# One-hot rows of a gate matrix: made and scaled by ScalarE as distance and relu, with a higher pace of gathered rows in two stages

## The chip, the cores and the metric

The kernel runs on one core of a Trainium2 chip. The metric is the device time of one launch in microseconds (us). Engines are named as in the profile: PE (TensorE, matmuls), DVE (VectorE), ACT (ScalarE), POOL (GpSimd) and SP (SyncE, which issues transfers).

## The reference, cut to what matters

Two layers work on 640 tokens of width 1024. Each layer ends in a mixer of 128 x 128 single-neuron experts ("PEER"). Per token and head, two lists of 128 scores give 16 candidates each, and the best 16 of their 256 sums are kept with a softmax gate:

```python
s1, i1 = lax.top_k(s[:, :, 0], PEER_TOPK)
s2, i2 = lax.top_k(s[:, :, 1], PEER_TOPK)
cand = s1[..., :, None] + s2[..., None, :]          # 16 x 16 per head
sc, pos = lax.top_k(cand, PEER_TOPK)
eidx = take_along_axis(i1[..., :, None] * N_KEYS + i2[..., None, :], pos)
gate = jax.nn.softmax(sc, axis=-1)
a = gelu(einsum('td,tkd->tk', xi, u_tab[ei]))       # 128 picks per token
y = einsum('tk,tkd->td', gi * a, v_tab[ei])
```

An expert's number is 128 x its row index + its column index, so the 128 picks of one token can be written as a 128 x 128 matrix of gates.

## The kernel before, in words

The mixer of a layer treats the five tiles of 128 tokens in two ways.

- **Two gathered tiles.** For each pick p (256 in all) POOL gathers 128 rows of `u` (`u_gather`, L1306) and later 128 rows of `v` (`v_gather`, L1310), 0.524 MB each. DVE multiplies a `u` row with the token's activations (`meet`, L1610) and adds a weighted `v` row (`add_row`, L1628). How far this has come at each step is set by `pace(i)`; `rows_by` follows `picks_by` by 14 picks and a step. ACT takes a gelu of eight dots at a time (`activate`, L1486).
- **Three dense tiles.** All 128 x 128 experts are run through. Step i (of 128) takes one tile of 128 experts: SP loads it in four transfers, DVE transposes it (`turn(i+2)`, L1601, two slots), PE multiplies it with the 384 tokens (`dots_of(i)`, L1370, 16 matmul instructions), ACT takes the gelu (L1446) and issues a store to DRAM (L1451). Then 128 steps of a second part load tiles of `v`, the stored activations and the gate matrices back; DVE multiplies gates in (`weigh`, L1635), and PE sums (L1417, 12 matmul instructions per tile, 48 per four tiles).

The gate matrices are made during the 128 steps of the first part, which are four stages of 32. In stage 0 DVE picks the best 16 of the gathered tiles' last heads; in stages 1 to 3 one dense tile's choice is decoded at the start (`decode`, steps 0 to 2 of the stage), turned by PE (`turn_choice`) and copied out of PSUM by ACT (`choice_out`, L1458). Then 16 groups of eight tokens follow, one at most in each step (`groups_at`): over 26 steps in stages 1 and 2, over 20 in stage 3. Written with X for a step with a group, the two orders are

```
stages 1, 2:  X.XX.X.XX.XX.X.XX.X.XX.XX
stage 3:      XXXX.XXXX.XXXX.XXXX
```

A group that belongs to step s goes through the engines so:

- DVE, step s: `one_hot` makes `hot_j` (L1590) and `hot_i` (L1592), each [128, 8, 128], by comparing an index with the column numbers.
- ACT, step s+1, behind `gelu(s+1)` and its store: `apply_gate` (L1465) multiplies `hot_i` by the gate, one activation for each token, in place.
- PE, step s+2, behind `dots_of(s+2)`: `place_gates` (L1387) waits for `gated` and for the `gates_out` of the group before, then makes eight 128 x 128 products (16 instructions).
- ACT, step s+3, ahead of `gelu(s+3)`: `gates_out` (L1475) copies the two halves from PSUM; behind every second group it issues a store.

Each engine runs its own instructions strictly in the order written; `hot_i` and `hot_j` have two slots, the PSUM banks of `dots_of` four, those of `place_gates` one per half.

Of the kernel before, what the change touches and what calls it, by code (L numbers as in the profile page):

```python
# [19 lines left out]
P = 128  # L20
# [1041 lines left out]
HOT = 8  # L1062
# [64 lines left out]
def pace(i):  # L1127

    stage, r = divmod(i, STAGE)
    if i < 0:  # L1130
        return FIRST_PICKS if i == -1 else 0
    if stage == 0:
        return 12 + 9 * (r + 1) // 8
    if stage in (1, 2):
        return 48 + 16 * (stage - 1) + (r + 1) // 2
    if stage == 3:
        return 80 + 9 * (r + 1) // 8
    return 116 + 6 * (i - STEPS + 1) // 5


def picks_by(i):
# [14 lines left out]
def peer(nc, s, m, a, l):  # L1156
# [66 lines left out]
    place = take(2 * H * TOPK)  # L1223
    pair = take(2 * H * TOPK).rearrange("p (s k) -> p s k", s=2)
    gate = take(H * TOPK).rearrange("p (h k) -> p h k", h=H)
    exp_sum = take(H)
    iota = take(P)
    chosen = take(3 * P).rearrange("p (s t) -> p s t", s=3)
    index = m.small[:, 0:256].bitcast(U32)
    own_gate = take(2 * P)  # L1230
    row_f = place[:, 0:P]
# [12 lines left out]

    with phase(nc, f"q_full q_out s_full s_out keys_full keys_out w_landed*2 late_landed*2 u_landed*{U_SLOTS} u_ready dots_full "
                   f"gelu_done act_stored*{ACT_SLOTS} iota_made chain_v soft_ready exp_ready decoded choice_full "
                   "choice_out hot_ready gated gates_full gates_out gates_stored*2 dotted gelu_ready weight_ready "
                   "dve_added v_landed*4 w_in_landed*2 g_landed*2 weighed tile_done") as (block, S):
        @block.sync
        def _(sp):  # L1250
# [83 lines left out]
        @block.tensor  # L1334
        def _(pe):
            def project(c, late):
                n, at = c // 4, c + CHUNKS * late
                if late:
                    pe.wait_ge(S.late_landed[n % 2], 64 * (n // 2 + 1))
                elif n < 2:  # L1340
                    m.early.wait(pe, n)
                else:
                    pe.wait_ge(S.w_landed[n % 2], 64)
                if at >= 2:
                    pe.wait_ge(S.q_out, at - 1)
                first, end = (N0, N) if late else (0, N0)
                w = late_slots[n % 2] if late else slots[n % 2]
                for k in range(KD):
                    mm = pe.matmul(m.ps[:, c % 2, 0:end - first], w[:, k, c % 4 * P:(c % 4 + 1) * P],  # L1349
                                   m.hT[:, k, first:end], start=(k == 0), stop=(k == KD - 1))  # L1350
                mm.then_inc(S.q_full, 1)

            def score(c, late):
                at = c + CHUNKS * late
                pe.wait_ge(S.q_out, at + 1)
                if at == 0:
                    pe.wait_ge(S.keys_out, 4)
                if at >= 2:
                    pe.wait_ge(S.s_out, at - 1)
                for t in range(DENSE if late else GATHERED):  # L1360
                    mm = pe.matmul(m.ps[:, 2 + c % 2, t * P:(t + 1) * P], q_cur[:, c % 2, t * P:(t + 1) * P], keysT[:, c],
                                   start=True, stop=True)
                mm.then_inc(S.s_full, 1)

            def dots_of(i):
                pe.wait_ge(S.u_ready, i + 1)
                if i >= 4:
                    pe.wait_ge(S.gelu_done, i - 3)
                for k in range(KD):
                    mm = pe.matmul(m.ps[:, i % 4, 0:ND], u_turned[:, i % 2, k], m.hT[:, k, N0:N], start=(k == 0),  # L1370
                                   stop=(k == KD - 1))
                mm.then_inc(S.dots_full, 1)

            def turn_choice(t):
                pe.wait_ge(S.decoded, GATHERED + t + 1)
                for c, part in enumerate((pair[:, 0], pair[:, 1], gate.rearrange("p h k -> p (h k)"))):
                    mm = pe.transpose(m.ps[:, 4, c * P:(c + 1) * P], part, m.ident[:])
                mm.then_inc(S.choice_full, 1)

            def place_gates(n):  # L1380
                pe.wait_ge(S.gated, n + 1)
                for half in range(2):
                    if n >= 1:
                        pe.wait_ge(S.gates_out, 2 * n + half - 1)
                    for c in range(4):
                        tok = 4 * half + c
                        mm = pe.matmul(m.ps[:, 6 + half, c * P:(c + 1) * P], hot_j[:, n % 2, tok], hot_i[:, n % 2, tok],  # L1387
                                       start=True, stop=True)
                    mm.then_inc(S.gates_full, 1)

            m.early.wait(pe, 2)
            for g in range(4):
                for i in range(4):
                    mm = pe.transpose(m.ps[:, 4 + g, i * P:(i + 1) * P], keys[:, 4 * g + i], m.ident[:])
                mm.then_inc(S.keys_full, 1)
            for at in range(2 * CHUNKS):
                project(at % CHUNKS, at // CHUNKS)
                if at >= 1:
                    score((at - 1) % CHUNKS, (at - 1) // CHUNKS)
            score(CHUNKS - 1, 1)  # L1400
            pe.wait_ge(S.s_out, 2 * CHUNKS)
            for i in range(STEPS):
                dots_of(i)
                if decode_at(i - 2) is not None and decode_at(i - 2)[1] == 2:
                    turn_choice(decode_at(i - 2)[0])
                for n in groups_at(i - 2):
                    place_gates(n)

            pe.wait_ge(S.gelu_done, TILES)
            pe.wait_ge(S.choice_out, DENSE)  # L1410
            for k in range(TILES):
                pe.wait_ge(S.weighed, k + 1)
                v = k // VBLOCK
                pe.wait_ge(S.v_landed[v % V_SLOTS], 16 * (v // V_SLOTS + 1))
                for o in range(2 * DENSE):
                    t, half = divmod(o, 2)
                    mm = pe.matmul(m.ps[:, o, :], w_in[k // ABLOCK % 2][:, k % ABLOCK, t * P:(t + 1) * P],  # L1417
                                   v_in[v % V_SLOTS][:, k % VBLOCK, half * 512:(half + 1) * 512], start=(k == 0),
                                   stop=(k == TILES - 1))
                mm.then_inc(S.tile_done, 1)  # L1420

        @block.scalar
        def _(act):
# [30 lines left out]
            def choice_out(t):  # L1454
                act.wait_ge(S.choice_full, t + 1)
                if t >= 1:
                    act.wait_ge(S.hot_ready, GROUPS * t)
                nc.scalar.activation(chosen, m.ps[:, 4, 0:3 * P].rearrange("p (s t) -> p s t", s=3), ACT.Copy)\  # L1458
                    .then_inc(S.choice_out, 1)

            def apply_gate(n):
                act.wait_ge(S.hot_ready, n + 1)
                for tok in range(HOT):
                    one, at = hot_i[:, n % 2, tok], n % GROUPS * HOT + tok
                    e = nc.scalar.activation(one, one, ACT.Copy, scale=chosen[:, 2, at:at + 1])  # L1465
                e.then_inc(S.gated, 1)

            def gates_out(n):
# [31 lines left out]
            for i in range(LAST):  # L1500
                if i < STEPS:
                    for n in groups_at(i - 3):
                        gates_out(n)
                    gelu(i)
                    store_acts(i)
                    if decode_at(i) is not None and decode_at(i)[1] == 0:
                        softmax(GATHERED + decode_at(i)[0])
                    if decode_at(i - 3) is not None and decode_at(i - 3)[1] == 2:
                        choice_out(decode_at(i - 3)[0])
                    for n in groups_at(i - 1):  # L1510
                        apply_gate(n)
                for half in halves_by(i - 1):
                    activate(half)

        @block.vector
        def _(dve):
# [65 lines left out]
            def one_hot(n):  # L1582
                t = n // GROUPS
                dve.wait_ge(S.choice_out, t + 1)
                if n >= 2:
                    dve.wait_ge(S.gates_full, 2 * (n - 1))
                grid = [P, HOT, P]
                toks = slice(n % GROUPS * HOT, (n % GROUPS + 1) * HOT)
                axis = iota.unsqueeze(1).to_broadcast(grid)
                c(dve.tensor_tensor(hot_j[:, n % 2], chosen[:, 1, toks].unsqueeze(2).to_broadcast(grid), axis,  # L1590
                                    ALU.is_equal))
                dve.tensor_tensor(hot_i[:, n % 2], chosen[:, 0, toks].unsqueeze(2).to_broadcast(grid), axis,  # L1592
                                  ALU.is_equal).then_inc(S.hot_ready, 1)

            def turn(i):
# [608 lines left out]
```

## Time and profile before

| | |
|---|---|
| time, median of 3 runs | 4857.65 us (4847.53 to 4859.39) |
| time of the profiled execution | 4848.87 us |
| its span | 4847.0 us |
| PE busy | 4338.9 us (90%) |
| DVE busy | 3063.9 us (63%) |
| ACT busy | 920.8 us (19%) |
| POOL busy | 1396.0 us (29%) |

The shares are averages over stages with different limits. The mixer's first part runs from about 1018 to 1819 us in the first layer and from about 3290 to 4096 us in the second; the second part runs to about 2543 and 4817 us.

### The profile page before, as it was taken

The page shows a single profiled execution, that of the slowest core. Times are in us where ns is not written, and L with a number is a line of the kernel's source. Part 1 is how long each engine was busy: PE and PEld are TensorE (multiplying, and loading weights), DVE is VectorE, ACT ScalarE, POOL GpSimd, SP SyncE. Part 2 cuts the span into 40 slices and gives each one's busy share as a digit, 9 for nine tenths or more (in the row PEclk, how much of TensorE's full clock was granted, in tenths as well). Part 3 has the DMA queues.
Part 4 walks back from the last instruction along what each step waited for, and adds up shares of the span by engine and source line. Part 5 has one row for each costly group of instructions (what it writes and reads, how often), then busy time and mean ns, then how long its engine had stood idle before and what let it go on. Part 6 is the DMA issues. An engine that isn't in the chain of part 4 may idle for free. (4 is left out here: it accounts for less than half of the span.)

```text
span 4847.0 us, 44244 instructions
## 1 busy us (share of the span) xinstructions
PE 4338.9 (90%) x14942; PEld 2440.8 (50%) x14942; DVE 3063.9 (63%) x5509; ACT 920.8 (19%) x1966; POOL 1396.0 (29%) x1300
## 2 busy tenths in 40 slices
PE   7997668988999998999997799798899999999997
PEld 2545564745566563444443444564466655444443
DVE  2004673789989876566552444488898987566565
ACT  1002221111334450000001143110143543000000
POOL 0001630124111244454430332022311134454452
PEclk9999878999999999999998889899999999999998
DMA  4117014679888899999972400658988999999996
GB/s 165 70 35 214 12 40 99 149 210 322 229 236 245 267 353 390 382 392 383 391 293 83 130 1 18 143 144 244 288 245 227 257 284 368 389 386 391 384 391 225
DMA packets 639152, 1147.92 MB, mean 237 GB/s; under 512 B 53540, under 2 KB 425380, under 8 KB 632648
## 3 DMA queue, kind: packets, MB, share of 16 engines
q1 hardware_dynamic: 445040, 507.40, 34.9%
q0 software_dynamic: 148032, 537.01, 31.5%
q10 hardware_dynamic: 45856, 100.69, 5.7%
q8 instruction: 120, 1.97, 0.2%
q14 instruction: 104, 0.85, 0.1%
HBM read 1040.78 MB, written 104.14 MB: 236 GB/s over the span
## 5 line engine op out<-in xcount | busy, mean ns | idle before, releaser
L1370 PE MATMUL ps<-hT,arena 128*128 128x384 f32 x4096 | 1377.8, 495 | 121.1 <-DVE arena L1601 120.6
L1370 PEld LDWEIGHTS ps<-hT,arena 128*128 128x128 f32 x4096 | 780.0, 193 | 666.3 <-DVE arena L1601 115.5
L1310 POOL DMA_INDIRECT arena<-in_peer_v,small x512 | 548.4, 1071 | 1444.8 <-DVE mod_shift L1628 1354.0
L1306 POOL DMA_INDIRECT arena<-in_peer_u,small x512 | 592.0, 1156 | 796.2 <-DVE tail L1610 454.3
L1417 PE MATMUL ps<-arena 128*128 128x512 f32 x1536 | 695.3, 614 | 92.2 <-DMA arena<-in_peer_v 92.2
L1417 PE MATMUL ps<-arena,mod_scale 128*128 128x512 f32 x1536 | 664.4, 592 | 0.0
L1628 DVE SCALAR_TENSOR_TENSOR mod_shift<-arena,tail,mod_shift 128x1024 f32<-128x1024 f32 x508 | 651.8, 1283 | 12.1 <-DVE h L1573 1.0
L1610 DVE CUSTOM_DVE_ANT_0 arena<-arena,h 128x1024 f32<-128x1024 f32 x512 | 617.3, 1215 | 15.5 <-DMA arena<-in_peer_u,small 12.6
L1417 PEld LDWEIGHTS ps<-arena 128*128 128x128 f32 x1536 | 301.0, 198 | 484.8 <-issue 482.9
L1417 PEld LDWEIGHTS ps<-arena,mod_scale 128*128 128x128 f32 x1536 | 291.8, 190 | 367.4 <-issue 366.9
L1601 DVE STREAM_TRANSPOSE arena<-arena 128x1024 f32<-128x1024 f32 x256 | 317.7, 1241 | 166.5 <-PE ps L1370 124.3
L1635 DVE TENSOR_TENSOR arena<-arena 128x384 f32<-128x384 f32 x128 | 71.2, 557 | 540.4 <-DMA arena<-act_rows 540.4
L1446 ACT ACTIVATE arena<-ps 128x384 f32<-128x384 f32 x256 | 125.4, 490 | 978.2 <-PE ps L1370 978.2
L1349 PE MATMUL ps<-hT,arena 128*128 128x256 f32 (+1 forms) x1024 | 291.4, 439 | 10.0 <-DMA arena<-in_peer_w_q 10.0
L1486 ACT ACTIVATE tail<-tail 128x8 f32<-128x8 f32 x64 | 13.3, 207 | 1341.0 <-DVE tail L1610 1336.5
L1465 ACT ACTIVATE arena<-arena,h 128x128 f32<-128x128 f32 x768 | 234.9, 388 | 38.8 <-ACT arena L1446 38.8
L1349 PEld LDWEIGHTS ps<-hT,arena 128*128 128x128 f32 x1024 | 193.7, 194 | 82.9 <-DMA arena<-in_peer_w_q 10.4
L542 PE MATMUL ps<-hT,arena 128*128 128x512 f32 x384 | 198.5, 599 | 2.2 <-PEq L70 2.2
L1387 PEld LDWEIGHTS ps<-arena,mod_scale 128*128 128x128 f32 x1536 | 186.6, 192 | 25.4
L1475 ACT ACTIVATE arena<-ps 128x512 f32<-128x512 f32 x192 | 185.7, 1064 | 16.8 <-PE ps L1387 16.8
L1387 PE MATMUL ps<-arena,mod_scale 128*128 128x128 f32 x1536 | 187.0, 275 | 0.0
L251 PE MATMUL ps<-hT,silu_c 128*2 128x128 f32 x1152 | 138.3, 281 | 42.8 <-DMA hT<-in_w_mod 42.2
(270 smaller groups left out, 3929.6 us busy)
## 6 DMA issues: line engine op xcount, KB each, us to landing
arena<-in_peer_u SPq DMA_DIRECT2D x1024, 128.0 KB, 5.5
arena<-in_peer_v SPq DMA_DIRECT2D x128, 1024.0 KB, 12.3
act_rows<-arena ACTq DMA_DIRECT2D x256, 192.0 KB, 5.2
gate_rows<-arena ACTq DMA_DIRECT2D x48, 1024.0 KB, 7.7
arena<-gate_rows SPq DMA_DIRECT2D x32, 1536.0 KB, 40.6
hT<-in_w_mod SPq DMA_DIRECT2D x144, 256.0 KB, 3.7
arena<-in_peer_w_q SPq DMA_DIRECT2D x64, 512.0 KB, 14.9
arena<-act_rows SPq DMA_DIRECT2D x32, 768.0 KB, 20.3
```

Source lines behind the costliest of these rows:

```text
L542: pe.matmul(m.ps[:, b, :], lhsT, m.hT[:, k, 0:512], start=first, stop=end)
L1306: pool.indirect_dma_start(u_rows[:, p % U_ROWS], None, u_table, at).then_inc(m.u_landed[p % U_ROWS], 16)
L1310: pool.indirect_dma_start(v_rows[:, p % V_ROWS], None, v_table, at).then_inc(m.v_landed[p % V_ROWS], 16)
L1349: mm = pe.matmul(m.ps[:, c % 2, 0:end - first], w[:, k, c % 4 * P:(c % 4 + 1) * P], m.hT[:, k, first:end], start=(k == 0), stop=(k == KD - 1))
L1370: mm = pe.matmul(m.ps[:, i % 4, 0:ND], u_turned[:, i % 2, k], m.hT[:, k, N0:N], start=(k == 0), stop=(k == KD - 1))
L1387: mm = pe.matmul(m.ps[:, 6 + half, c * P:(c + 1) * P], hot_j[:, n % 2, tok], hot_i[:, n % 2, tok], start=True, stop=True)
L1417: mm = pe.matmul(m.ps[:, o, :], w_in[k // ABLOCK % 2][:, k % ABLOCK, t * P:(t + 1) * P], v_in[v % V_SLOTS][:, k % VBLOCK, half * 512:(half ...
L1465: e = nc.scalar.activation(one, one, ACT.Copy, scale=chosen[:, 2, at:at + 1])
L1475: nc.scalar.activation(gates[:, g % 2, :, at:at + 4].rearrange("p i t -> p t i"), m.ps[:, 6 + half, :].rearrange("p (t i) -> p t i", t=4), ...
L1601: dve.transpose(u_turned[:, i % 2].rearrange("p c (m a) -> p m c a", m=4), u_raw[:, i % U_SLOTS].rearrange("p m (c b) -> p m c b", b=32)). ...
L1610: dve.tensor_tensor_reduce(row, row, m.h[:, p // P], 1.0, 0.0, ALU.mult, ALU.add, dots[:, half % 2, j:j + 1]).then_inc(S.dotted, 1)
L1628: dve.scalar_tensor_tensor(y, row, by, y, ALU.mult, ALU.add).then_inc(S.dve_added, 1)
```

## The change

- `pace`: in stages 1 and 2 three picks in four steps instead of two, so that 16 more of the 256 picks are done when the second part begins; later values move up by 16.
- DVE makes only `hot_j`. ACT makes the gated `hot_i`: for each of eight tokens first |column number - index| (Abs with a bias for each partition), then, when all eight are done, relu(gate - gate x distance) in place (Relu with a scale and a bias for each partition).
- `choice_out` copies four parts in three activations, two of them with the sign turned.
- PE waits for `hot_ready` besides `gated`; DVE's wait between its two comparisons goes.

```diff
@@ pace
     if stage in (1, 2):
-        return 48 + 16 * (stage - 1) + (r + 1) // 2
+        return 48 + 24 * (stage - 1) + 3 * (r + 1) // 4
     if stage == 3:
-        return 80 + 9 * (r + 1) // 8
-    return 116 + 6 * (i - STEPS + 1) // 5
+        return 96 + 9 * (r + 1) // 8
+    return 132 + 6 * (i - STEPS + 1) // 5
@@ peer
-    exp_sum = take(H)
+    exp_sum = m.tail[:, 48:48 + H]
-    chosen = take(3 * P).rearrange("p (s t) -> p s t", s=3)
+    chosen = take(4 * P).rearrange("p (s t) -> p s t", s=4)
@@ place_gates
                 pe.wait_ge(S.gated, n + 1)
+                pe.wait_ge(S.hot_ready, n + 1)
@@ choice_out
+                    act.wait_ge(S.gated, GROUPS * t)
-                nc.scalar.activation(chosen, m.ps[:, 4, 0:3 * P].rearrange("p (s t) -> p s t", s=3), ACT.Copy)\
+                nc.scalar.activation(chosen[:, 0], m.ps[:, 4, 0:P], ACT.Copy, scale=-1.0)
+                nc.scalar.activation(chosen[:, 3], m.ps[:, 4, 2 * P:3 * P], ACT.Copy, scale=-1.0)
+                nc.scalar.activation(chosen[:, 1:3], m.ps[:, 4, P:3 * P].rearrange("p (s t) -> p s t", s=2), ACT.Copy)\
                     .then_inc(S.choice_out, 1)
-            def apply_gate(n):
-                act.wait_ge(S.hot_ready, n + 1)
+            def gated_hot(n):
+                if n % GROUPS == 0:
+                    act.wait_ge(S.choice_out, n // GROUPS + 1)
+                if n >= 2:
+                    act.wait_ge(S.gates_full, 2 * (n - 1))
+                for tok in range(HOT):
+                    at = n % GROUPS * HOT + tok
+                    nc.scalar.activation(hot_i[:, n % 2, tok], iota, ACT.Abs, bias=chosen[:, 0, at:at + 1])\
+                        .then_inc(S.distance, 1)
+                act.wait_ge(S.distance, HOT * (n + 1))
                 for tok in range(HOT):
                     one, at = hot_i[:, n % 2, tok], n % GROUPS * HOT + tok
-                    e = nc.scalar.activation(one, one, ACT.Copy, scale=chosen[:, 2, at:at + 1])
+                    e = nc.scalar.activation(one, one, ACT.Relu, scale=chosen[:, 3, at:at + 1],
+                                             bias=chosen[:, 2, at:at + 1])
                 e.then_inc(S.gated, 1)
@@ one_hot
-                c(dve.tensor_tensor(hot_j[:, n % 2], chosen[:, 1, toks].unsqueeze(2).to_broadcast(grid), axis,
-                                    ALU.is_equal))
-                dve.tensor_tensor(hot_i[:, n % 2], chosen[:, 0, toks].unsqueeze(2).to_broadcast(grid), axis,
+                dve.tensor_tensor(hot_j[:, n % 2], chosen[:, 1, toks].unsqueeze(2).to_broadcast(grid), axis,
                                   ALU.is_equal).then_inc(S.hot_ready, 1)
```

## Rows read from the trace of the kernel before

**Rows 1.** Stretches: busy us (instructions) by engine, PE clock, DMA share, GB/s.
```profile
1466.50:1610.20 143.70, 143.70 (x595) 94.95 (x594) 129.45 (x250) 72.31 (x164) 22.06 (x24) 1.00 0.88 253
1671.90:1819.20 147.30, 146.79 (x620) 97.69 (x618) 119.09 (x129) 78.41 (x180) 61.36 (x52) 1.00 1.04 348
1820.00:2545.00 725.00, 676.77 (x1536) 296.52 (x1536) 427.64 (x598) 3.76 (x18) 330.81 (x289) 0.97 0.99 372
```

**Rows 2.** Timeline in stage 2: start us, us, engine, line, what, [idle before <-releaser].
```profile
1492.00 0.49 ACT L1446 ACTIVATE arena<-ps 128x384 f32<-128x384 f32 x1 [4.02 <-PE ps L1370]
1492.52 0.33 ACTq L1451 DMA_DIRECT2D act_rows<-arena  x1
1492.89 2.45 ACT L1465 ACTIVATE arena<-arena,h 128x128 f32<-128x128 f32 x8 [0.40 <-ACT arena L1446]
...
1496.96 1.95 PE L1387 MATMUL ps<-arena,mod_scale 128*128 128x128 f32 x16
1497.16 0.49 ACT L1446 ACTIVATE arena<-ps 128x384 f32<-128x384 f32 x1 [1.82 <-PE ps L1370]
...
1498.74 10.49 PE L1370 MATMUL ps<-hT,arena 128*128 128x384 f32 x32
...
1504.11 0.49 ACT L1446 ACTIVATE arena<-ps 128x384 f32<-128x384 f32 x1 [4.09 <-PE ps L1370]
```

**Rows 3.** ACT's timeline in a run of groups of stage 3.
```profile
1679.30 2.45 ACT L1465 ACTIVATE arena<-arena,h 128x128 f32<-128x128 f32 x8 [0.40 <-ACT arena L1446]
1681.65 1.94 ACT L1475 ACTIVATE arena<-ps 128x512 f32<-128x512 f32 x2
...
1685.35 0.49 ACT L1446 ACTIVATE arena<-ps 128x384 f32<-128x384 f32 x1 [1.76 <-PE ps L1370]
```

**Rows 4.** ACT's groups, whole run: count | busy us, mean ns | idle before.
```profile
L1440 ACT ACT_TABLE_LOAD x8 | 10.3, 1283 | 2.4 <-ACT arena L1446 2.3
...
L2107 ACT ACTIVATE arena<-ps,small 128x128 f32<-128x128 f32 x16 | 5.9, 367 | 15.7 <-DVE small L2066 8.3 <-DVE small L2063 7.4
...
L2120 ACT ACTIVATE arena<-ps 128x128 f32<-128x128 f32 x16 | 4.3, 266 | 0.2 <-PE ps L2000 0.2
```

**Rows 5.** DVE's groups in the first stretch of rows 1 (stage 2).
```profile
L1592 DVE TENSOR_TENSOR arena<-h 128x1024 f32<-128x1024 f32 x15 | 18.4, 1225 | 0.5
...
L1628 DVE SCALAR_TENSOR_TENSOR mod_shift<-arena,tail,mod_shift 128x1024 f32<-128x1024 f32 x12 | 15.3, 1273 | 0.2
L1610 DVE CUSTOM_DVE_ANT_0 arena<-arena,h 128x1024 f32<-128x1024 f32 x12 | 14.6, 1220 | 0.2
```

**Rows 6.** Timeline at the start of stage 1.
```profile
1204.22 1.25 DVE L1601 STREAM_TRANSPOSE arena<-arena 128x1024 f32<-128x1024 f32 x1 [4.34 <-DMA arena<-in_peer_u]
...
1205.52 10.59 PE L1370 MATMUL ps<-hT,arena 128*128 128x384 f32 x32 [2.08 <-DVE arena L1601]
...
1236.19 1.24 DVE L1601 STREAM_TRANSPOSE arena<-arena 128x1024 f32<-128x1024 f32 x1
...
1241.35 20.81 PE L1370 MATMUL ps<-hT,arena 128*128 128x384 f32 x64
```

**Rows 7.** PE's timeline in the last quarter of the second part, first layer.
```profile
2371.20 20.84 PE L1417 MATMUL ps<-arena 128*128 128x512 f32 x48 [1.80 <-DMA arena<-in_peer_v]
...
2416.56 23.69 PE L1417 MATMUL ps<-arena 128*128 128x512 f32 x48 [3.92 <-DMA arena<-in_peer_v]
2440.09 20.76 PE L1417 MATMUL ps<-arena,mod_scale 128*128 128x512 f32 x48
```

**Rows 8.** PE's waits in the second part, first layer: us, times, longest.
```profile
PE ps L1417 <- DMA arena<-in_peer_v: 47.8, 12, 12.3
```

**Rows 9.** PE's timeline in stage 0.
```profile
1122.18 8.21 PE L1370 MATMUL ps<-hT,arena 128*128 128x384 f32 x20 [2.60 <-DVE arena L1601]
```

**Rows 10.** Stretches around two waits of PE, columns as in rows 1.
```profile
1122.00:1125.00 3.00, 2.81 (x5) 1.59 (x6) 2.79 (x11) 0.00 (x0) 2.30 (x3) 0.50 1.03 304
2371.00:2395.00 24.00, 23.80 (x56) 10.67 (x57) 23.73 (x34) 0.21 (x1) 17.28 (x16) 1.00 1.03 392
```

More of the change, by code:

```diff
@@ L1246, in peer @@
                    f"gelu_done act_stored*{ACT_SLOTS} iota_made chain_v soft_ready exp_ready decoded choice_full "
-                   "choice_out hot_ready gated gates_full gates_out gates_stored*2 dotted gelu_ready weight_ready "
+                   "choice_out hot_ready distance gated gates_full gates_out gates_stored*2 dotted gelu_ready weight_ready "
                    "dve_added v_landed*4 w_in_landed*2 g_landed*2 weighed tile_done") as (block, S):
@@ L1510, in _ @@
                     for n in groups_at(i - 1):
-                        apply_gate(n)
+                        gated_hot(n)
                 for half in halves_by(i - 1):
```

## The prediction, as it was put on record

> **What bounds the kernel now.** I read the stretches by stage first, then the timeline of a single step, then the groups of the engines that the edit touches, and last the waits of the second part. In the steady part of stage 2 PE is busy for all of its 143.70 us and DVE for 129.45; in stage 3 it is 146.79 of 147.30 against 119.09 [rows 1]. PE sets the time there, and DVE, though loaded to 90%, follows. ACT looks free with 72.31 us, but its share says nothing about when its results are wanted, which the timeline shows. Between two gelus lie 5.16 us for a step without a group (1492.00 to 1497.16) and 6.95 for one with a group (to 1504.11); the difference, 1.79, is PE's 16 small matmuls [rows 2]. These are PE's own lengths: 32 instructions of `dots_of` take 10.49 in one piece [rows 2]. In the second part the transfer engines are taken for 0.99 of the time, and PE waits 47.8 us a layer for `v` tiles [rows 1, 8].
>
> So two questions decide. Does less work on DVE help where DVE only follows? And is ACT's doubled work ready when PE, which runs in order, comes to `place_gates`?
>
> **DVE: one comparison less, more picks.** In stage 2's stretch 15 comparisons of L1592 go, 18.4 us. The 23 steps take on 0.25 more picks each, 5.75, at 1.22 for the product and 1.27 for the sum [rows 5], 14.3 us. DVE's load goes from 129.4 to about 125 of 143.7, stays under PE's, and nothing follows from it. If its load were above PE's the surplus would show as waits of PE for L1601. In the 20 group steps of stage 3 DVE only gets freer. At a stage's start one more pick falls due behind the transposes that PE waits for; the next transposed tile was ready at 1237.43 and PE began on it at 1241.35 [rows 6], so 3.9 us cover the 1.2. DVE's part is costed at nothing.
>
> **ACT: the new batch.** Now eight activations take 2.45 from the first start to the last end [rows 2]. The Abs batch has the same shape and, like the old one, one operand for each partition: 2.45. Then ACT waits for its own last result; the nearest such hand-over is from gelu's end at 1492.49 to the store issued on it at 1492.52, 0.03 [rows 2]. The Relu batch has two such operands. No row shows an activation with two. The nearest price is that of the one bias operand of L2107, 367 ns against 266 for L2120 with none, both 128x128 from PSUM [rows 4]: 0.10. I take 2.45 + 8 x 0.10 = 3.26. The batch is then G = 2.45 + 0.03 + 3.26 = 5.74 instead of 2.45. Below, the second operand costs nothing: G = 4.93. Above, the hand-over costs what stands idle ahead of L1465 now, 0.40 [rows 2]: G = 6.11.
>
> The Trainium skill, "ScalarE: Activation LUTs", section "What ACT_TABLE_LOAD costs", gives 93 ns for each pointer operand and the same 93 as the overlap of neighbours; by it, as an estimate, the Relu batch takes 3.2 and the loss below falls by some 6 us (0.06 for each of 96 groups). No row of the trace before shows two operands. The same page's "Rules for kernel authors" speaks against the edit: relu and multiplication belong on VectorE.
>
> **First group of a run.** A group behind an empty step is the tightest case. Gelu began at 1492.00, the batch at 1492.89, and it was done at 1495.34; PE's first small matmul came at 1496.96 [rows 2]. With G = 5.74 the batch ends at 1498.63. PE restarts 0.05 behind its releaser (1205.47 to 1205.52), and a restarted stretch lasts 0.10 longer (10.59 against 10.49) [rows 2, 6]. The group so ends 1498.63 + 0.05 + 0.10 - 1496.96 = **1.82 us** later than now. The old slack hid growth up to G = 3.92. All that stands behind on PE, the next `dots_of` first, moves with it, and DVE, which waits for `dots_of`, too; nothing in these stages can give it back.
>
> **Second of a run.** Let E be the end of the first batch. PE would begin the second group at E + 0.05 + 0.10 + 6.95 = E + 7.10. ACT goes on with a gelu that is already due: 0.49, the gap of 0.40, and 5.74; then it copies out the first group. Neighbours overlap by 0.10 (1681.75 to 1681.65) [rows 3], twice: the copies begin at E + 6.43. Since two of them take 1.94 [rows 3], I allow 1.07 to the first half's end: E + 7.50. PE needs that half empty, because the products of both groups go to the same bank: E + 7.65, or **0.55** late.
>
> **Third and fourth.** Here ACT alone sets the pace: copies 1.94 less the overlap of 0.10, gelu and gap 0.89, batch 5.74, less about 0.1 of overlap, together 8.4, and 0.36 more behind every second group for its store. Against PE's 6.95 that is 1.45 and 1.8, together **3.25**.
>
> **The sum.** The order of groups gives 10 runs in each of stages 1 and 2, six of them pairs: 10 x 1.82 + 6 x 0.55 = 21.5, twice 43.0. Stage 3 has four runs of four: 4 x (1.82 + 0.55 + 3.25) = 22.5. A layer loses 65.5, both 131. With G = 4.93 the terms are 1.01, nothing and 1.6: 30.7 a layer, 61 in all. With 6.11 each of the 48 groups adds 0.37: 167 in all.
>
> `choice_out` takes three activations for one, under 1 us, at a point where ACT idles for a gelu [rows 2] and the first batch comes a step later: nothing, or with the cover gone 1 us for each of six. PE's second wait, for `hot_ready`, is two steps old when it is reached. Each Abs's increment is not costed. Below nothing there is no room: ACT does strictly more for each group.
>
> **The second part.** 16 picks fewer, 32 gathers of 0.524 MB, 16.8 MB a layer. They run at 6 in 5 steps, so the gathers end 13 tiles earlier. PE's last waits for `v` come at 2371 (1.80) and 2416 (3.92); from 2440.09 on it runs without one, 48 instructions in 20.76 [rows 7]. The earlier end moves this quiet stretch forward by 13 x 5.15 = 67 us, to about 2373, and takes the wait at 2416 away, with the slow stretch behind it (23.69 against 20.76, 2.93): 6.85 a layer, **13.7** in all. Below, none of it; above, the wait at 2371 as well, 17.
>
> **Total.** From the profiled execution's own 4848.87: + 131 - 13.7 = **4966 us**. The median of the runs lies 8.8 above that execution, which is inside the spread of the forecast. The bounds are 4848.87 + 61 - 17 = 4893 and 4848.87 + 167 = 5016.
>
> **Rivals.**
>
> *The second part pays it back.* Its transfers are saturated [rows 1], so 16.8 MB less at 372 GB/s could be worth 45 us a layer instead of 6.85, if the waits along its whole length shrank. What PE can get back is 47.8 less the longest, 12.3, at its start [rows 8], and the slow stretches. Against: the gathers keep their rate per tile and only stop sooner. Time: 4848.87 + 131 - 90 = 4890. Together with the cheap Relu (61) it would be 4820, faster; the point from which that decides is a gain in the second part above ACT's loss.
>
> *ACT's work stays hidden.* If a run of eight took under 1.95 us, G would stay under 3.92 and PE would wait for no batch; the time would be 4848.87 - 13.7 = 4835. For it speaks that ACT idles half of these stages; against it the 2.45 of the same shape.
>
> *The clock falls.* A wait of 2.60 in stage 0 came with clock 0.50, the lower of the two levels (1.2 GHz) [rows 9, 10], and its 20 instructions took 8.21 where 20/32 of 10.33, and 0.16 for the last one's end, make 6.6: 1.6 lost. The wait of 1.80 at 2371 left it at 1.00 [rows 7, 10]. If every wait of 1.4 us or more (24 first groups and 8 later ones in each layer) cost 1.6 more, 102 us come on top: 5068. The Trainium skill, "TensorE: Matmul & The Clock Gate", section on the second failure mode, says that frequent short pauses between groups of matmuls make the clock swing; the row of 1.80 does not show it, but there the pauses are rare.
>
> *A table load in each batch.* ACT's function tables are loaded 1.28 us at a time [rows 4]; now Copy and Gelu alternate without one. If Abs or Relu needed another, two for each of 96 groups would add 246 us. I give it 1 in 50.
>
> **Chances.** The forecast, a loss of 61 to 167 on ACT and the small gain behind: 0.76. The second part pays back: 0.10, of which 0.02 end faster. Hidden: 0.04. Clock: 0.08. Tables: 0.02. The range 4890 to 5016 holds the first two but for the faster end. A measurement here can't tell less than about 0.3% from no change. Slower by more than that: 0.92; within it: 0.03; faster: 0.05.
>
> **What would show it.** After the change, L1387 on PE should wait for ACT (L1479 or thereabouts, the Relu) some 24 times a layer by near 1.5 us or more, where now it never waits; a group step should be 8.8 long behind an empty one, 7.5 as second of a pair; eight Abs should take 2.45 and eight Relu near 3.3; ACT's idle time ahead of gelu should nearly vanish in stage 3; DVE should be less busy than PE throughout. Steps of 5.16 and 6.95 as before would make the prediction wrong, and so would a second part shorter by 30 us or more.

## The result, and the profile after

The changed kernel takes 4946.00 us (median of 4, 4942.83 to 4954.36) against 4857.62 before (median of 4). The ratio over the runs is 1.0189, 95% interval 1.0170 to 1.0208; that of the two medians is 1.0182. The forecast was 4966, slower. The profiled execution has a span of 4943.2, so 96.2 more than before.

The steady part of stage 2, stage 3 and the second part, first layer, answer to [rows 1]; busy us and instructions by engine, then PE clock, DMA share and GB/s:

```profile
1492.00:1654.10 162.10, 147.36 (x595) 93.85 (x594) 125.71 (x253) 115.42 (x278) 37.10 (x36) 1.00 0.89 261
1717.80:1885.90 168.10, 150.90 (x624) 96.88 (x622) 100.36 (x112) 124.18 (x300) 51.10 (x52) 1.00 0.98 314
1886.00:2597.00 711.00, 671.78 (x1536) 294.51 (x1536) 389.02 (x548) 3.34 (x16) 296.34 (x257) 0.98 0.95 353
```

The 143.70 us of stage 2 have become 162.10 with the same 595 matmul instructions, and the 147.30 of stage 3 are 168.10 (624 instructions against 620). PE no longer fills either, ACT has gone from 72 to 115 and from 78 to 124, and the clock stays at 1.00. DVE is at 125.71, as worked out (about 125). Who kept PE waiting is in the view of waits over stage 2 and over stage 3 (us in total, times, longest); before the change PE waited for no engine in the two stretches of [rows 1]:

```profile
PE ps L1388 <- ACT arena L1478: 15.0, 10, 1.5
PE ps L1388 <- ACT arena L1489: 1.3, 5, 0.4
```
```profile
PE ps L1388 <- ACT arena L1489: 12.2, 12, 1.8
PE ps L1388 <- ACT arena L1478: 6.0, 4, 1.5
```

L1388 is `place_gates`, L1478 the Relu, L1489 `gates_out`. Ten waits for the Relu in stage 2 are the ten runs of groups, and four in stage 3 are its four runs. In the runs of four the rest waits for the copies that stand behind the next batch on ACT. There ACT goes from one piece of work to the next with no idle time over 0.5 us, and the steps get longer for it (compare [rows 3]):

```profile
1762.30 1.90 ACT L1489 ACTIVATE arena<-ps 128x512 f32<-128x512 f32 x2
1764.00 0.52 ACT L1447 ACTIVATE arena<-ps 128x384 f32<-128x384 f32 x1
...
1764.96 2.45 ACT L1473 ACTIVATE arena<-h 128x128 f32<-128x128 f32 x8 [0.44 <-PE ps L1388]
1767.45 3.19 ACT L1478 ACTIVATE arena<-arena,h 128x128 f32<-128x128 f32 x8
1770.54 1.92 ACT L1489 ACTIVATE arena<-ps 128x512 f32<-128x512 f32 x2
...
1772.92 0.49 ACT L1447 ACTIVATE arena<-ps 128x384 f32<-128x384 f32 x1 [0.46 <-ACT arena L1489]
```

From gelu to gelu this group takes 8.92, where a group took 6.95. ACT's timeline of one pair, to be laid beside [rows 2]:

```profile
1499.85 2.45 ACT L1473 ACTIVATE arena<-h 128x128 f32<-128x128 f32 x8 [0.40 <-ACT arena L1447]
1502.33 3.19 ACT L1478 ACTIVATE arena<-arena,h 128x128 f32<-128x128 f32 x8
1505.42 0.47 ACT L1447 ACTIVATE arena<-ps 128x384 f32<-128x384 f32 x1
...
1506.29 2.45 ACT L1473 ACTIVATE arena<-h 128x128 f32<-128x128 f32 x8 [0.41 <-ACT arena L1447]
1508.77 3.19 ACT L1478 ACTIVATE arena<-arena,h 128x128 f32<-128x128 f32 x8
1511.87 1.90 ACT L1489 ACTIVATE arena<-ps 128x512 f32<-128x512 f32 x2
```

and PE's of the same time:

```profile
1493.59 10.49 PE L1370 MATMUL ps<-hT,arena 128*128 128x384 f32 x32
1505.57 2.05 PE L1388 MATMUL ps<-arena,mod_scale 128*128 128x128 f32 x16 [1.49 <-ACT arena L1478]
1507.45 5.33 PE L1370 MATMUL ps<-hT,arena 128*128 128x384 f32 x16
1513.02 2.02 PE L1388 MATMUL ps<-arena,mod_scale 128*128 128x128 f32 x16 [0.24 <-ACT arena L1489]
1514.87 5.33 PE L1370 MATMUL ps<-hT,arena 128*128 128x384 f32 x16
```

The batch lasts from 1499.85 to 1505.52, and PE starts its small matmuls 0.05 later. The next gelu had been due for a while: it begins while the last Relu is still ending, where in [rows 2] ACT stood idle ahead of every gelu. The second group waits for the first half of the copies that begin at 1511.87.

At the second part's end, PE's last waits for `v` (compare [rows 7]) are

```profile
2386.68 20.84 PE L1418 MATMUL ps<-arena 128*128 128x512 f32 x48 [2.60 <-DMA arena<-in_peer_v]
2407.36 20.76 PE L1418 MATMUL ps<-arena,mod_scale 128*128 128x512 f32 x48
2430.07 20.84 PE L1418 MATMUL ps<-arena 128*128 128x512 f32 x48 [1.95 <-DMA arena<-in_peer_v]
```

Each row is four tiles of `v`. The wait before tile 96 (1.95) is the last one; that before tile 104 with its slow stretch (3.92 and 23.69 in [rows 7]) is gone. The second part also starts sooner, as the first row before and the first after show:

```profile
1831.02 22.92 PE L1417 MATMUL ps<-arena 128*128 128x512 f32 x48 [12.33 <-DMA arena<-in_peer_v]
1892.07 8.26 PE L1418 MATMUL ps<-arena 128*128 128x512 f32 x13 [6.72 <-DMA arena<-in_peer_v]
```

PE waits 6.72 where it waited 12.33.

To see where the 96 us went I take lengths by stage from ACT's timeline: a stage from the end of the gelu of the stage before's last step to that of its own last step, stage 0 from the end of its first gelu, the second part from the last gelu to the end of its last matmul. In us, first layer / second layer:

```
                stage 0        stage 1        stage 2        stage 3        second part
before          179.9 / 185.1  207.6 / 208.3  203.8 / 203.7  209.0 / 209.0  724.0 / 720.4
changed         183.3 / 180.9  226.5 / 225.6  224.0 / 223.9  231.8 / 231.7  709.2 / 708.8
```

Stages 1 to 3 lose 61.9 and 60.2, together 122.1; the second parts gain 14.8 and 11.6, together 26.4. The rest is +0.5.

### The profile page after: what moved, and what is told of

The parts are those of the page before. It is cut to its first block and busy times, and to the rows that moved or that the text cites. A ratio compares the mean times of both kernels' runs of the same rounds, so it can differ in the third digit from the quotient of the medians.

```text
span 4943.2 us, 44928 instructions
## 1 busy us (share of the span) xinstructions
PE 4355.6 (88%) x14942; PEld 2434.1 (49%) x14942; DVE 2950.8 (60%) x5413; ACT 1215.9 (25%) x2746; POOL 1382.4 (28%) x1300
## 5 line engine op out<-in xcount | busy, mean ns | idle before, releaser
L1478 ACT ACTIVATE arena<-arena,h 128x128 f32<-128x128 f32 x768 | 306.0, 480 | 3.2
L1388 PE MATMUL ps<-arena,mod_scale 128*128 128x128 f32 x1536 | 195.6, 280 | 102.3 <-ACT arena L1478 71.8
L1388 PEld LDWEIGHTS ps<-arena,mod_scale 128*128 128x128 f32 x1536 | 178.7, 191 | 160.0 <-ACT arena L1478 101.4
L1473 ACT ACTIVATE arena<-h 128x128 f32<-128x128 f32 x768 | 234.9, 388 | 39.3 <-ACT arena L1447 32.6
L1489 ACT ACTIVATE arena<-ps 128x512 f32<-128x512 f32 x192 | 184.5, 1057 | 24.6 <-PE ps L1388 24.6
## 6 DMA issues: line engine op xcount, KB each, us to landing
arena<-in_peer_w_q SPq DMA_DIRECT2D x64, 512.0 KB, 14.8
```

Source lines behind the costliest of these rows:

```text
L1473: nc.scalar.activation(hot_i[:, n % 2, tok], iota, ACT.Abs, bias=chosen[:, 0, at:at + 1])\
L1478: e = nc.scalar.activation(one, one, ACT.Relu, scale=chosen[:, 3, at:at + 1], bias=chosen[:, 2, at:at + 1])
```

## The experiments

Each was run beside the kernel before on the same chip; ratios are to that. Lengths by stage are as above.

**Pace alone.** The kernel before with the new `pace`:

```diff
-        return 48 + 16 * (stage - 1) + (r + 1) // 2
+        return 48 + 24 * (stage - 1) + 3 * (r + 1) // 4
-        return 80 + 9 * (r + 1) // 8
-    return 116 + 6 * (i - STEPS + 1) // 5
+        return 96 + 9 * (r + 1) // 8
+    return 132 + 6 * (i - STEPS + 1) // 5
```

> Only the pace of the changed kernel; the one-hot and the gate are made as before. Theory (ACT's batch delays PE, the picks are innocent): PE has no wait for ACT; DVE now carries both comparisons and the extra picks, 129.4 + 14.3 = 143.7 us of stage 2's 143.7, so it stands at its limit: 0 to 9 us lost in each of stages 1 and 2; the second part gains 7 a layer from the earlier end of the gathers. Time between 4835 and 4870. Rival (the extra picks cause the loss): stages 1 and 2 grow by some 20 us each as in the changed kernel, time above 4920.

Measured: 4856.98, ratio 1.0014 (1.0002 to 1.0026). Stages 1 to 3: 212.8 / 213.1, 208.2 / 208.2, 209.5 / 209.4; second part 716.9 / 713.7. Stages 1 and 2 lose 4 to 5 each instead of 17 to 20. DVE stands at its limit there, and PE now waits for its transposes, as stage 2's stretch and its waits show:

```profile
1472.30:1621.20 148.90, 145.95 (x595) 95.03 (x594) 143.26 (x271) 72.12 (x166) 39.77 (x34) 1.00 0.94 280
```
```profile
PE ps L1370 <- DVE arena L1601: 2.2, 4, 1.1
```

The second part gains 7 a layer. So the picks are not the cause of the loss, and the pace alone is worth nothing while DVE does both comparisons.

**ACT alone.** The changed kernel with the old pace (the lines above the other way round).

> Only the move of the gated one-hot to ACT; the pace as before. Theory: stages 1, 2 and 3 grow by the same 18 to 20, 20 and 23 us a layer as in the changed kernel; the second part keeps its wait at tile 104, and only the 4 to 5 us at its start are gained, if these come from the longer stage 3 and not from the picks; time about 4850 + 122 - 9 = 4963, above the changed kernel by 15 or so. Rival (picks): the stages stay within 5 us of before, time below 4880. Rival for the start of the second part (the picks gain it): no gain there, time 4972.

Measured: 4959.78, ratio 1.0228 (1.0202 to 1.0255). Stages 1 to 3: 228.5 / 227.0, 223.9 / 223.8, 231.8 / 231.9; second part 716.0 / 716.0. The loss in the stages is all there without one pick more. The wait before tile 104 is back (4.3 and 4.1), and yet the start of the second part is short:

```profile
1890.14 10.15 PE L1418 MATMUL ps<-arena 128*128 128x512 f32 x18 [7.34 <-DMA arena<-in_peer_v]
```

With the pace alone it was 14.19. So the two gains of the second part have two causes: the wait at tile 104 goes with the picks, the short start comes with ACT's slowing of the first part, and of stage 3 in particular: the next experiment slows that alone and keeps it (6.2 and 7.2).

**Abs ahead of gelu.** The changed kernel, with ACT's program turned round in one place:

```diff
-            def gated_hot(n):
+            def distances(n):
                 ...                      # two waits, then the eight Abs, as before
+
+            def gated_hot(n):
                 act.wait_ge(S.distance, HOT * (n + 1))
                 ...                      # the eight Relu, as before
@@ the loop over steps
                     for n in groups_at(i - 3):
                         gates_out(n)
+                    for n in groups_at(i - 1):
+                        distances(n)
                     gelu(i)
```

> The changed kernel with one move: ACT takes the eight Abs of a group ahead of the gelu of the same step, where it idles for PE, so that only the eight Relu (3.19 us) stand between gelu and PE's small matmuls. Theory (latency behind gelu counts in stages 1 and 2, ACT's total in stage 3): no wait at first and second groups, stages 1 and 2 within 2 us of before; in the runs of four ACT still has 8.4 us a step against 6.95, so stage 3 keeps 5 to 14 us of its 23; second part 12 us a layer shorter as in the changed kernel. Time 4835 to 4855. Rival (ACT's total work counts everywhere): stages 1 and 2 keep most of their 20 us, time above 4920.

Measured: 4845.95, ratio 0.9996 (0.9985 to 1.0006). Stages 1 to 3: 207.7 / 208.0, 203.6 / 202.2, 217.7 / 216.9; second part 710.1 / 710.2. The same instructions on the same engine, and the 39 us a layer of stages 1 and 2 are gone. ACT's timeline shows them between gelus, in time that was idle:

```profile
1502.78 2.44 ACT L1473 ACTIVATE arena<-h 128x128 f32<-128x128 f32 x8 [0.40 <-ACT arena L1491]
1506.49 0.49 ACT L1447 ACTIVATE arena<-ps 128x384 f32<-128x384 f32 x1 [1.26 <-PE ps L1370]
...
1507.38 3.19 ACT L1480 ACTIVATE arena<-arena,h 128x128 f32<-128x128 f32 x8 [0.40 <-ACT arena L1447]
```

What is left in stage 3 is a wait for the copies, not for the Relu (L1491 is `gates_out` here):

```profile
PE ps L1388 <- ACT arena L1491: 8.0, 8, 1.5
```

**One comparison on DVE.** The kernel before without L1592. It leaves `hot_i` out, so that its gate matrices mean nothing; only its time is of use.

```diff
-                c(dve.tensor_tensor(hot_j[:, n % 2], chosen[:, 1, toks].unsqueeze(2).to_broadcast(grid), axis,
-                                    ALU.is_equal))
-                dve.tensor_tensor(hot_i[:, n % 2], chosen[:, 0, toks].unsqueeze(2).to_broadcast(grid), axis,
+                dve.tensor_tensor(hot_j[:, n % 2], chosen[:, 1, toks].unsqueeze(2).to_broadcast(grid), axis,
                                   ALU.is_equal).then_inc(S.hot_ready, 1)
```

> The kernel before without DVE's second comparison (L1592): hot_i is not made, and ACT multiplies what stands in the slot, so the gate matrices are left out of the computation. Theory (DVE follows PE in stages 1 to 3): 96 comparisons of 1.2 us less on DVE, and the time stays within 0.3% of before (4845 to 4865). Rival (DVE's relief is worth its own time): up to 115 us less, about 4740.

Measured: 4846.59, ratio 0.9988 (0.9976 to 1.0000). Stages 1 to 3: 207.7 / 209.4, 203.5 / 202.5, 209.0 / 208.8. With 114 us of work off DVE (busy 3063.9 before, 2950.3 here) the stages are as long as before within 1.2: DVE's relief by itself is worth nothing there that can be told apart.

**Stage 3 as before.** Abs ahead of gelu in stages 1 and 2; in stage 3 DVE makes both one-hots and ACT scales.

```diff
@@ choice_out
+                if t == 2:
+                    ...                  # one Copy of three parts, as before the change
+                    return
@@ distances
+                if n >= 2 * GROUPS:
+                    return
@@ gated_hot
+                if n >= 2 * GROUPS:
+                    ...                  # eight Copy with the gate as scale, as before the change
+                    return
@@ one_hot
+                if n >= 2 * GROUPS:
+                    c(dve.tensor_tensor(hot_i[:, n % 2], chosen[:, 0, toks].unsqueeze(2).to_broadcast(grid), axis,
+                                        ALU.is_equal))
```

> Abs ahead of gelu in stages 1 and 2; in stage 3 DVE makes both one-hots and ACT only scales, as before the change; pace of the changed kernel. Theory: all three stages are as long as before (208, 204, 209 a layer within 2), the wait at tile 104 of the second part is gone (7 a layer), the start of the second part is as before: about 4835, 0.3% under before. Rival (some of the loss in stage 3 comes from the gathers' higher count and not from ACT): stage 3 stays above 212, time near 4845.

Measured: 4839.60, ratio 0.9971 (0.9958 to 0.9983). Stages 1 to 3: 206.3 / 208.9, 203.6 / 202.3, 207.8 / 208.4; second part 713.4 / 717.8. The two stretches of rows 1 in this kernel:

```profile
1467.50:1612.40 144.90, 144.90 (x605) 96.14 (x604) 126.29 (x255) 116.88 (x286) 37.91 (x36) 1.00 0.99 295
1672.90:1820.20 147.30, 146.73 (x620) 97.62 (x618) 119.19 (x129) 78.23 (x179) 61.86 (x52) 1.00 1.05 353
```

ACT has as much to do in stage 2 as in the changed kernel (116.88), and PE is busy for every microsecond. This is the one version that beats both kernels, by 0.3% against before.

**Stage 3 wider.** Abs ahead of gelu everywhere, and 24 steps instead of 20 for stage 3's groups:

```diff
-    first, steps = 16 * (stage - 1), 20 if stage == 3 else 26
+    first, steps = 16 * (stage - 1), 24 if stage == 3 else 26
```

> Abs ahead of gelu in all three stages, and stage 3's 16 groups spread over 24 steps instead of 20, two in three. Theory (ACT's total sets stage 3): three steps need 2 x 8.4 + 0.9 + 0.36 = 18.1 of ACT against 2 x 6.95 + 5.16 = 19.1 of PE, so the 8.7 a layer that stage 3 still lost goes down to 0 to 2; the 5 us gained at the second part's start go with it. Time 4833 to 4842. Rival (the loss in stage 3 comes from a wait between the engines and not from the total): stage 3 stays above 215, time near 4846.

Measured: 4845.94, ratio 0.9989 (0.9977 to 1.0000). Stages 1 to 3: 208.6 / 209.8, 203.6 / 202.4, 207.8 / 207.2; second part 717.4 / 721.5. The time is 4 above the range that I had expected. Stage 3's loss is gone, which fits ACT's total over the runs of four; spreading the groups also breaks up these runs, so it doesn't tell ACT's total from anything else that needs four groups in a row. The second part gives more back than I expected: PE now waits 14.90 at its start in the first layer. The last gates are made later, and SP's load of the gates, which stands ahead of the first `v` tiles and waits for the gates' stores, goes out at 1823.09, 2.2 after the start of the last gelu, where before the change it went out 14.7 ahead of it (1803.99 and 1818.72).

**One pick a step.** The two last kernels with one pick in each step of stages 1 and 2:

```diff
-        return 48 + 24 * (stage - 1) + 3 * (r + 1) // 4
+        return 48 + 32 * (stage - 1) + (r + 1)
-        return 96 + 9 * (r + 1) // 8
-    return 132 + 6 * (i - STEPS + 1) // 5
+        return 112 + 9 * (r + 1) // 8
+    return 148 + 6 * (i - STEPS + 1) // 5
```

> As the run before, with one pick in each step of stages 1 and 2, so that another 16 picks are done when the second part begins. Theory: DVE's load in stage 2 rises from 125 to near 140 of 143.7 and PE still hides it but for 0 to 5 us a stage; the gathers end another 13 tiles earlier, where only the waits at tiles 96 and 88 stand (1.5 and 2.6, without a slow stretch): 2 to 4 a layer more, and the two nearly cancel: 4825 to 4840. Rival (each gathered megabyte is worth its transfer time, 45 us a layer): 4770.

> The run before with one pick in each step of stages 1 and 2. Theory: as for one pick a step above: 2 to 4 us a layer less in the second part, 0 to 5 a stage more in stages 1 and 2: 4825 to 4842. Rival: 4770.

Measured: 4871.19, ratio 1.0040 (1.0024 to 1.0055), and 4878.16, ratio 1.0053 (1.0035 to 1.0071). Both expectations were missed. With stage 3 as before, stages 1 and 2 are 216.0 / 218.2 and 211.4 / 210.0 long and the second part 711.3 / 713.8; with stage 3 wider they are 214.3 / 214.4 and 211.8 / 211.5, and the second part 717.3 / 714.0. The load on DVE is what I had worked out, near 140:

```profile
1480.80:1628.30 147.50, 146.34 (x605) 95.83 (x604) 139.63 (x280) 116.47 (x286) 54.37 (x46) 1.00 1.05 326
```

but the stages are 5 to 10 longer each than at the lower pace. In stage 2 of the first layer, with stage 3 as before, 2.6 of 7.8 us fall into this stretch (147.50 against 144.90 for the same 605 instructions). DVE waits only once there, near the end and for a `u` tile (see the last section); up to that point it goes from one instruction to the next, and PE's wait for a transpose, 0.7 at 1569.95, is DVE's doing. Ahead of the stretch PE waits 10.3 for the first transposes instead of 6.2, and one of these transposes had itself waited 3.3 for its `u` tile (1421.88), with the transfer engines at 1.05 in the stretch. How this second piece divides between DVE and the transfers is open.

## Why the prediction was right, step by step

- **PE sets the time, DVE follows.** Right: one comparison less on DVE changed no stage by more than 1.2.
- **The batch, G = 5.74.** Measured 2.45 + 0.03 + 3.19 = 5.67. The group view has the Relu at 480 ns and the Abs at 388, so the second operand costs 0.092; I had 0.10 from L2107 and L2120. The page "ScalarE: Activation LUTs" of the Trainium skill, section "What ACT_TABLE_LOAD costs", has 93 ns for each pointer operand, and this trace agrees. Its "Rules for kernel authors" put relu on VectorE for the time per element; what decided here was the place in ACT's order. The same 16 activations of a group made the kernel 1.9% slower behind gelu, and with the Abs ahead of it stages 1 and 2 were as long as before.

```profile
L1478 ACT ACTIVATE arena<-arena,h 128x128 f32<-128x128 f32 x112 | 44.6, 480 | 0.5
L1473 ACT ACTIVATE arena<-h 128x128 f32<-128x128 f32 x112 | 34.3, 388 | 5.7 <-ACT arena L1447 5.7
```

- **First group 1.82, second 0.55.** Gelu to gelu a lone group now takes 6.44 + 7.42 where 5.16 + 6.95 stood: 1.75 more. A pair takes 21.28 instead of 19.06: 2.22, against 2.37. Four lone groups and six pairs make 20.3, against 21.5; measured 20.2 in stage 2. Stage 1 lost 18.9 and 17.3. On PE, from one `dots_of` to the next, the step of the pair shown above that comes behind an empty one is 8.70 long (1493.59 to 1507.45, less 5.16) and the second 7.42, where the forecast had 8.8 and 7.5. PE's waits for the Relu are 24 a layer, 1.5 each:

```profile
PE ps L1388 <- ACT arena L1478: 71.8, 48, 1.6
```

- **Runs of four, 5.62 each.** The first run takes 6.50 + 8.33 + 8.87 + 8.21 + 6.65 = 38.56 instead of 32.96: 5.60; the other three of the first layer take 5.4 to 5.5 more. Stage 3 lost 22.8 and 22.7, against 22.5, of which 0.9 stems from the last pair of stage 2, which ends in it. One sign came only in part: in stage 3's stretch ACT's idle time ahead of gelu fell from 62.6 to 33.2, for it vanished within the runs and stayed between and behind them.
- **ACT in sum.** 122.1 against 131. The mechanism held. The terms of stages 1 and 2 were 6% too large (21.5 against 20.3 a stage), and stage 1 lost 1 to 3 us less than that: 0.9 of its last pair falls into stage 2, and its first five steps were 0.7 and 2.2 shorter than before.
- **The second part.** This term was mis-sized: 13.7 forecast, 26.4 measured. The wait before tile 104 went as forecast (matmul to matmul 712.2 to 703.0 and 710.3 to 702.4). The picks alone are worth 6.2 to 9.0 a layer there (with the old pace it is 709.2 and 708.8, with the pace alone 703.2 and 703.0), against 6.85. The step that was missing is the start: it shrank from 11.8 and 10.1, gelu to first matmul, to 6.2 and 6.5. ACT alone shows that at the old pace (6.8 and 7.2), and it is absent wherever stage 3 has its old length (13.7 and 10.7 with the pace alone, 8.7 to 15.5 in the other runs). SP's queue shows where it lies. It issues the load of stored activations ahead of the first `v` tiles; the first three rows are before the change, the others after it, with the last gelu beside them:

```profile
1804.48 17.03 SPq L1293 DMA_DIRECT2D arena<-act_rows  x1
1818.72 0.49 ACT L1446 ACTIVATE arena<-ps 128x384 f32<-128x384 f32 x1 [4.67 <-PE ps L1370]
1821.57 2.47 SPq L1300 DMA_DIRECT2D arena<-in_peer_v  x2
1870.49 6.41 SPq L1293 DMA_DIRECT2D arena<-act_rows  x1
1876.95 3.00 SPq L1300 DMA_DIRECT2D arena<-in_peer_v  x2
1885.39 0.49 ACT L1447 ACTIVATE arena<-ps 128x384 f32<-128x384 f32 x1 [4.67 <-PE ps L1370]
```

  SP spent 17.03 on that load before and 6.41 after (second layer 14.49 and 6.90; pace alone 18.53 and 14.74, ACT alone 7.13 and 9.13). So the first `v` tiles were asked for 2.9 behind the start of the last gelu before and 8.4 ahead of it after; they then took longer (15.1 from issue to PE's first matmul, 9.5 before), which used up half of the lead. Why SP spends less there isn't shown. Stage 3 moved 348 GB/s at a DMA share of 1.04 before [rows 1] and 314 at 0.98 after; that the longer stage lets its transfers catch up fits this, but no run tests it.
- **The rivals.** The second part did not pay it back; a further 16 picks took only 2.0 and 4.4 us more from its matmuls with stage 3 as before (703.5 to 701.5 and 704.1 to 699.7), and 1.2 and 6.9 with stage 3 wider. ACT's work was not hidden. The clock did not fall: it stands at 1.00 in both stretches of the first part shown above, with 14 waits of 1.5 and 12 of 1.0 on the mean. The section on the second failure mode in "TensorE: Matmul & The Clock Gate" of the Trainium skill tells of another kernel, in bf16, whose frequent short pauses made the clock swing; these fp32 stretches do not show it. No table load came between Abs, Relu and gelu.

## What to carry to other kernels

An engine that idles half of a stage can still be the one that delays it: count what stands between the event that it waits for and the event that waits for it, and compare that with the time the waiting engine needs to get there, group by group. If the work doesn't depend on that event, put it ahead of the wait in the engine's program before taking it off the engine; here that order alone was worth some 94 us (from 1.0189 to 0.9996 of the time before). Where groups come without a gap, the engine's total for each counts as well: in stage 3 the same order took back 14 to 15 of 23 us and left 8 to 9.

## What the runs showed that I had not expected

A stage that is slowed by another engine gave some of it back where the next part begins with a transfer: 3.6 to 5.6 us a layer in the changed kernel. And DVE is full before its busy share says so. These are its waits in the steady part of stage 2, before, with the pace alone and with one pick a step (stage 3 as before):

```profile
DVE arena L1601 <- PE ps L1370: 10.2, 8, 3.5
DVE arena L1601 <- PE ps L1370: 1.5, 1, 1.5
DVE arena L1633 <- DMA arena<-in_peer_u: 4.2, 1, 4.2
```

Before, it waits eight times for PE. With the pace alone it is busy for 143.26 of 148.90 us and waits once; the other 4.1 us are gaps of under 0.04 us each between some 270 instructions. With one pick a step it is busy for 139.63 of 147.50, and besides 3.7 us of such gaps it waits only for a late tile. To see how far an engine is from its limit, look at its waits and not at its busy share.
